# A two-layer streaming encoder: the first norm's squares kept apart, and the first seven-product unit's sums moved

**Trace summary.** How to read it: one execution, slowest core, us unless ns; L and a number is a source line. 1 busy time by engine, 2 the same in 40 slices (tenths; PEclk the granted TensorE clock), 3 DMA queues, 4 the chain that set the end, 5 groups by cost and what they waited for, 6 DMA issues and landing times.

```text
span 2115.6 us, 40337 instructions
## 1 busy us (share of the span) xinstructions
PE 2073.4 (98%) x14418; PEld 1936.3 (92%) x14418; DVE 1536.2 (73%) x3307; ACT 1161.2 (55%) x2565; POOL 529.4 (25%) x415
## 2 busy tenths in 40 slices
PE   8999999999999999999999999999999999999999
PEld 7998868888998999999999987788889989999999
DVE  5467877646848989898645678766477599898984
ACT  4236776566434666566432467665663356566652
POOL 1120030200021554445211200203000234544450
PEclk9999999999999999999999999999999999999999
DMA  5224224233330232222322331341424312222232
GB/s 195 92 85 139 90 79 134 78 94 131 124 120 31 78 103 71 90 76 92 109 99 83 116 117 68 102 139 60 148 78 130 110 44 77 91 75 95 71 105 76
DMA packets 95605, 205.97 MB, mean 97 GB/s; under 512 B 21232, under 2 KB 50544, under 8 KB 95088
## 3 DMA queue, kind: packets, MB, share of 16 engines
q1 hardware_dynamic: 95408, 203.40, 29.5%
HBM read 179.41 MB, written 23.95 MB: 96 GB/s over the span
## 4 chain that ended last, share of the span: by engine, by line
PE 78%; DVE 11%; ACT 4%; DVEq 3%; issue 2%; POOL 1%; DMA 0%; SPq 0%; ACTq 0%
PE ps L1092 15%; PE ps L1018 9%; PE ps L1579 9%; PE ps L1581 9%; PE ps L1580 9%; PE ps L1038 7%; PE ps L1104 5%; DVE op_lo L2764 3%; PE ps L1269 2%; PE ps L1289 2%; PE ps L1165 2%; PE ps L1210 1%; DVEq L2239 1%; PE ps L1383 1%; DVEq L2845 1%
## 5 line engine op out<-in xcount | busy, mean ns | idle before, releaser
L2246 DVE TENSOR_TENSOR w_lo<-raw,w_hi 128x1024 fp32r<-128x1024 f32 (+4 forms) x128 | 146.0, 1141 | 168.3 <-ACT w_hi L1625 163.8
L1092 PE MATMUL ps<-h_hi,w_hi 128*128 128x320 f32 x768 | 246.0, 320 | 0.0
L1092 PE MATMUL ps<-h_hi,w_lo 128*128 128x320 f32 x768 | 237.3, 309 | 0.0
L1092 PE MATMUL ps<-h_lo,w_hi 128*128 128x320 f32 x768 | 237.2, 309 | 0.0
L1625 ACT ACTIVATE w_hi<-raw 128x1024 fp32r<-128x1024 f32 (+4 forms) x128 | 125.8, 983 | 197.2 <-PE ps L1018 115.1
L2199 POOL TENSOR_TENSOR rsq<-ssq,mhalf 128x12 f32<-128x12 f32 (+3 forms) x56 | 117.0, 2090 | 418.8 <-DVE ssq L2358 359.2
L1579 PE MATMUL ps<-th_hi,op_hi 128*128 128x320 f32 x640 | 202.2, 316 | 15.0 <-DVE part L2832 15.0
L2764 DVE TENSOR_TENSOR op_lo<-w_sums,op_hi 128x512 fp32r<-128x512 f32 (+1 forms) x256 | 186.8, 730 | 17.0 <-ACT op_hi L1625 2.6
L1581 PE MATMUL ps<-th_hi,op_lo 128*128 128x320 f32 x640 | 199.1, 311 | 0.0
L1580 PE MATMUL ps<-th_lo,op_hi 128*128 128x320 f32 x640 | 199.0, 311 | 0.0
L1625 ACT ACTIVATE op_hi<-w_sums 128x512 fp32r<-128x512 f32 (+1 forms) x256 | 147.6, 588 | 89.1 <-PE ps L1581 75.7
(11 more groups left out here) (415 smaller groups left out, 6211.2 us busy)
## 6 DMA issues: line engine op xcount, KB each, us to landing
raw<-in_weights SPq DMA_DIRECT2D x176, 512.0 KB, 3.5
raw<-in_weights SPq DMA_DIRECT2D x72, 384.0 KB, 3.0
gates<-gst SPq DMA_DIRECT2D x72, 160.0 KB, 1.8
g<-gates SPq DMA_DIRECT2D x12, 960.0 KB, 6.8
ktb<-in_cache_fox_kt SPq DMA_DIRECT2D x16, 384.0 KB, 4.7
vc<-in_cache_fox_v SPq DMA_DIRECT2D x16, 384.0 KB, 3.7
out_y_t<-x_sb SPq DMA_DIRECT2D x12, 320.0 KB, 2.2
raw<-in_weights SPq DMA_DIRECT2D x8, 416.0 KB, 3.1
```

Source lines behind the costliest of these rows:

```text
L1092: mm = pe.matmul(ps[:, 5, 0:HALF], w[:, kk * P:(kk + 1) * P], h_pair[x][:, kk, half * HALF:(half + 1) * HALF], start=kk == 0 and n == 0, s ...
L2246: return dve.tensor_tensor(low[:, 0:width], raw[raw_slot(c)][:, 0:width], high[:, 0:width].bitcast(F32), ALU.subtract)
```

**Starting point.**

| | before |
|---|---|
| time, median of 3 (lowest to highest) | 2116.78 us (2116.57 to 2119.43) |
| profiled execution: time, span | 2117.41 us, 2115.6 us |
| TensorE busy | 2073.4 us (98%) |
| VectorE busy | 1536.2 us (73%) |
| ScalarE busy | 1161.2 us (55%) |
| GpSimd busy | 529.4 us (25%) |
| first scaled tile of the first norm begins (VectorE) | 20.31 us |
| first product of the projection begins (TensorE) | 23.03 us |
| TensorE idle, put down to VectorE's sums of products, whole span | 15.0 us in 22 waits, the longest 4.2 us |

**Task.**

```python
def _rms(x, g):
    xf = x.astype(jnp.float32)
    y = xf * lax.rsqrt(jnp.mean(xf * xf, axis=-1, keepdims=True) + EPS) * g.astype(jnp.float32)
    return y.astype(x.dtype)

def _layer(x, past, p):
    ...
    h = _rms(x, p['norm_mix'])
    (fq, fk, fv, fg, bq, bk, bv, iq, ik, iw, cqa, ckva, ckpe) = jnp.split(
        h @ p['w_in'], _split_points(IN_SPLITS), axis=-1)
    ...
    h2 = _rms(x, p['norm_ffn'])
    gt, up = jnp.split(h2 @ p['w_ffn_in'], 2, axis=-1)
    x = x + (jax.nn.silu(gt) * up) @ p['w_ffn_out']
```

**Modification.** In the first norm of layer 0 each of the eight squares gets a buffer of its own, so that ScalarE no longer waits for sums. VectorE now adds up the first part (in place of GpSimd), and the second part's sums over tiles and partitions are made by TensorE, in eight steps of three matmuls, which stand behind the first and the second chunk of the projection's first part. The second part's spread moves from behind the third chunk to behind the fourth. The copies of the bias table move from the start of VectorE's program into the norm, fewer unread products stand in TensorE's, and some high and low halves change places. In the first unit of seven products (of both layers), VectorE adds products 1 and 2 ahead of the low half of operand 6 instead of behind the next unit's first operands, and GpSimd begins the next unit's weight sums after operand 5 instead of operand 3.

```diff
squares, square_sum, diag = home("squares", [P, 2, NTOK], F32, "sg"), home("square_sum", [P, NTOK], F32, "ff_act0"), home("diag", [P, TT, P], F32, "ff_act1")
+        first_squares = home("first_squares", [P, KD, NTOK], F32, "act")
         raw += [home(f"raw{k}", [P, 1024], F32, "rx", 4096 * (k - 2)) for k in (2, 3)]
...
         x_in, y_out = sig("x_in", 16 * KD), sig("y_out", 16 * KD)
-        squared, square_summed, first_summed = sig("squared", 4 * KD), sig("square_summed", 4 * (KD - 2), -(KD - 2)), sig("first_summed")
+        squared, square_summed, first_summed = sig("squared", 4 * KD), sig("square_summed", 4 * (KD - 2), -2 * (KD - 2)), sig("first_summed")
         ln_summed, ln_sum, ln_root, diag_made, ln_spread = (sig(n, 4) for n in ("ln_summed", "ln_sum", "ln_root", "diag_made", "ln_spread"))
...
                     pe.wait_ge(squared.sem, squared.at(L, 2 * KD * q + square_at(first, KD - 1, p) + 1))
-                    if first and p:
+                    if first:
                         pe.wait_ge(first_summed.sem, KD - 2)
...
                         pe.wait_ge(square_summed.sem, square_summed.at(L, 2 * (KD - 2) * q + summed_at(first, KD - 2, p) + 1))
+                    last_squares = first_squares[:, KD - 1, :] if first else squares[:, 1, :]
                     for n, t in enumerate(PART_TILES[p]):
-                        for k, rows in enumerate((square_sum[:, t * P:(t + 1) * P], squares[:, 1, t * P:(t + 1) * P])):
+                        for k, rows in enumerate((square_sum[:, t * P:(t + 1) * P], last_squares[:, t * P:(t + 1) * P])):
                             mm = pe.matmul(ps[:, norm_banks(q, L, p)[0], 2 * n:2 * n + 2], rows, cst("ones", 0, 2), start=k == 0, stop=k == 1)
                     mm.then_inc(ln_summed.sem, 1)
+
+                def first_sums(steps):
+
+                    for k in steps:
+                        pe.wait_ge(squared.sem, square_at(True, k, 1) + 1)
+                        for n, t in enumerate(PART_TILES[1]):
+                            mm = pe.matmul(ps[:, 3 + n, 0:2], first_squares[:, k, t * P:(t + 1) * P], cst("ones", 0, 2), start=k == 0, stop=k == KD - 1)
+                    if steps[-1] == KD - 1:
+                        mm.then_inc(ln_summed.sem, 1)
...
                 if L == 0:
-                    unread_products(7)
+                    unread_products(2)
                     norm_sum(0, 0)
-                    unread_products(8)
+                    unread_products(4)
                     norm_spread(0, 0)
...
                             row_part(k, GROUPS[0][1], h_pair, 2 * k, k == 0, k == 3, PROJ_BANK[t], t)
-                        if (p, k) == (0, 0):
+                        if (p, k) in ((0, 0), (0, 1)) and L == 0:
+                            first_sums(range(4 * k, 4 * k + 4))
+                        if (p, k) == (0, 0) and L:
                             norm_sum(0, 1)
-                        if (p, k) == (0, 2):
+                        if (p, k) == (0, 2 if L else 3):
                             norm_spread(0, 1)
...
                         act.wait_ge(x0_in[4 * p + k // 2].sem, 16)
-                    elif q:
+                        act.activation(first_squares[:, k, PARTS[p]], x_sb[:, k, PARTS[p]], ACT.Square, scale=D ** -0.5).then_inc(squared.sem, 1)
+                        return
+                    if q:
                         act.wait_ge(x_added.sem, x_added.at(layer, n + 1))
...
                     if k >= 2:
-                        if first and p:
-                            act.wait_ge(first_summed.sem, max(1, k - 2))
-                        else:
-                            act.wait_ge(square_summed.sem, square_summed.at(layer, 2 * (KD - 2) * q + summed_at(first, max(1, k - 2), p) + 1))
+                        act.wait_ge(square_summed.sem, square_summed.at(layer, 2 * (KD - 2) * q + summed_at(first, max(1, k - 2), p) + 1))
                     act.activation(squares[:, k % 2, PARTS[p]], x_sb[:, k, PARTS[p]], ACT.Square, scale=D ** -0.5).then_inc(squared.sem, 1)
...
                         square(0, k, 0)
+                    first_part(0)
                     for k in range(4):
-                        square(0, k, 1)
-                    first_part(0)
-                    for k in range(4, KD):
                         square(0, k, 1)
...
                         norm_hi(0, 0, k)
-                        if k in (1, 5, 7):
-                            first_part({1: 1, 5: 2, 7: 3}[k])
+                        if k < 4:
+                            square(0, 4 + k, 1)
+                        if k in (1, 3, 5):
+                            first_part((k + 1) // 2)
                 for k in range(KD):
...
                 if L == 0:
-                    sum_squares(0, 0, [(k, 0) for k in range(1, KD - 1)])
                     root(0, 0, 0)
...
                         pool.wait_ge(chunk_landed[raw_slot(c + u)].sem, chunk_landed[raw_slot(c + u)].at(L, 16 * LANDED[c + u]))
-                    pool.wait_ge(lo_made.sem, lo_made.at(L, made_by(s - 1, 3)))
+                    pool.wait_ge(lo_made.sem, lo_made.at(L, made_by(s - 1, 3 if s > 1 else 5)))
                     if s == 1:
...
         def _(dve):
-            dve.wait_ge(tab_done.sem, DH)
-            for h in (0, 2, 1, 3):
-                dve.tensor_copy(bvec[:, h, 0:SEQ], ps[:, h, :])
-            dve.tensor_copy(bvec[:, :, SEQ:NTOK], ps[:, 4, :].rearrange("p (h n) -> p h n", h=DH)).then_inc(tab_late.sem, 1)
             dve.wait_ge(norms_in.sem, 16)
...
                     src = ps[:, norm_banks(q, layer, p)[0], 0:2 * len(tiles)].rearrange("p (t e) -> p t e", e=2)[:, :, 0]
+                    if p and q + layer == 0:
+                        src = ps[:, 3:6, 0]
                     dve.tensor_scalar(lnss[:, tiles.start:tiles.stop], src, EPS, None, ALU.add).then_inc(ln_sum.sem, 1)
...
-                    a = square_sum[:, PARTS[1]]
-                    dve.wait_ge(squared.sem, square_at(True, k, 1) + 1)
+                    a = square_sum[:, PARTS[0]]
+                    dve.wait_ge(squared.sem, square_at(True, k, 0) + 1)
                     dve.drain()
-                    dve.tensor_tensor(a, squares[:, 0, PARTS[1]] if k == 1 else a, squares[:, k % 2, PARTS[1]], ALU.add).then_inc(first_summed.sem, 1)
+                    dve.tensor_tensor(a, first_squares[:, 0, PARTS[0]] if k == 1 else a, first_squares[:, k, PARTS[0]], ALU.add).then_inc(first_summed.sem, 1)
+
+                def table_out(h):
+
+                    dve.wait_ge(tab_done.sem, DH)
+                    dve.tensor_copy(bvec[:, h, 0:SEQ], ps[:, h, :])
                 if L == 0:
+                    for k in range(1, KD - 1):
+                        sum_first(k)
                     mean_square(0, 0)
-                    sum_first(1)
+                    table_out(0)
+                    table_out(2)
                     diagonal(0, 0)
-                    sum_first(2)
+                    table_out(1)
+                    table_out(3)
+                    dve.tensor_copy(bvec[:, :, SEQ:NTOK], ps[:, 4, :].rearrange("p (h n) -> p h n", h=DH)).then_inc(tab_late.sem, 1)
+                    scaled(0, 0, 0)
                     first_low(0)
-                    for k in (3, 4, 5):
-                        sum_first(k)
-                    scaled(0, 0, 0)
-                    sum_first(6)
                     for k in range(KD):
...
                         rest(0, 0, k)
-                        if k in (1, 5, 7):
-                            first_low({1: 1, 5: 2, 7: 3}[k])
-                mean_square(0, 1)
-                diagonal(0, 1)
+                        if k in (1, 3, 5):
+                            first_low((k + 1) // 2)
+                        if k == 5:
+                            mean_square(0, 1)
+                    diagonal(0, 1)
+                else:
+                    mean_square(0, 1)
+                    diagonal(0, 1)
                 scaled(0, 1, 0)
...
+                def product_sum(s, i, dst, a):
+
+                    dve.wait_ge(w_used.sem, w_used.at(L, used_by(s, i)))
+                    return dve.tensor_tensor(dst, a, ps[:, product_bank(s, i), 0:HALF], ALU.add).then_inc(part_made.sem, 1)
+
                 def operand_lo(s, i):
...
                 operand_lo(0, 5)
+                dve.wait_ge(first_out.sem, first_out.at(L, 1))
+                product_sum(0, 1, part[0][:, :], sg[:, 0, second])
+                dve.drain()
+                product_sum(0, 2, part[1][:, :], part[0][:, :])
+                dve.drain()
                 operand_lo(0, 6)
...
                     def summed(dst, a, i):
-                        dve.wait_ge(w_used.sem, w_used.at(L, used_by(s, i)))
-                        return dve.tensor_tensor(dst, a, at(i), ALU.add).then_inc(part_made.sem, 1)
+                        return product_sum(s, i, dst, a)
...
                             pair_total(m, 1)
-                        if i == 1:
+                        if i == 1 and s:
```

(2 more changed lines are left out.)

**Outcome.** New time over old: 1.0026, so close to no change.

| | before | after |
|---|---|---|
| time, median of 16 (lowest to highest) | 2117.34 us (2114.84 to 2120.68) | 2123.85 us (2120.08 to 2126.66) |
| ratio, 95% interval | | 1.0026 [1.0018, 1.0034] |
| span of the profiled run | 2115.6 us | 2124.1 us |
| projection's first product | 23.03 us | 19.14 us |
| second part's first product, idle time ahead of it | 36.10 us, 0.84 us | 43.05 us, 2.94 us |

The account below looks back on a forecast made before the run. TensorE was taken to bound the kernel. The norm's terms, -3 + 4 + 2 + 1, gave about +4 us and the two layers' units -1.5 us: 2116.8 + 4 - 1.5 = 2119.3 us, range 2110 to 2124.

Parts of the forecast that it names:

- Earlier start of the projection: First norm: squares no longer wait for sums and fewer unread products stand ahead, so the first product starts about 3 us earlier.
- More work on TensorE: First norm: the second part's sums grow from six matmuls to twenty-four, 3.75 us more on TensorE, entered as +4 us.
- The uncovered spread: Second part's spread now follows the fourth chunk, nothing fills the wait: about 3 us more idling, entered as +2 us.
- Low clock: Ahead of the second part: the low clock may follow the spread's idling, about 1.4 us, entered as +1 us.
- more still at the low clock: Second part's twenty-four sums: would cost more than the 3.75 us of added work at the low clock; no size given.
- The first seven-product unit: Feed-forward, each layer: the 4.22 us gap closes but mostly reappears before product 6 or the next unit's fourth product; -0.7 us.

**Why the prediction was right in direction and short in size.**

The measured time, 2123.85 us, is 0.26% above the 2117.34 us of before, about 5.5 us. The forecast's sum, 2119.3 us, stood 2.5 us above the 2116.8 us of before that it started from: the right way, less than half the size, with "slower" given a chance of 0.32 and "within 0.2%" the larger one of 0.43. That the time still lies inside the range, 0.15 us below its upper end, is luck.

**The main cause is the second part's sums of squares, which the change gave to TensorE as twenty-four matmuls of two columns: their work, 4.0 us more than before, and the low clock that they bring.** Eighteen such matmuls added to the kernel before, with nothing else changed, made it slower by 0.34% [0.22%, 0.47%], about 7.2 us. The second cause is the spread of the second part's roots, moved behind the last chunk that could cover it. With the sums made 128 columns wide, and so without their low clock, the changed kernel took 1.0018 [1.0009, 1.0028] of the time before; with the spread moved back by one chunk instead, 1.0014 [1.0005, 1.0024]; with both, 0.9993 [0.9983, 1.0002]. So the low clock behind the sums is worth 0.08% or 0.21%, and the late spread 0.12% or 0.25%, by whether the other is still there; which of these two weighs more is not shown, but without both no loss is left. The work of the sums remains in that last kernel, and the projection's earlier start (3.4 us there) makes up for most of it.

Point by point, from the profiled runs, in which the norm lost 8.4 us:

- Earlier start of the projection, foretold as 3 us: right. 23.03 us became 19.14 us, 3.9 us.
- More work on TensorE, foretold as 4 us: right as to work. At the full clock twelve sums took 2.60 us, so twenty-four are 5.2 us instead of 1.25 us, 4.0 us more.
- The uncovered spread, foretold as about 3 us more idling but entered in the sum as 2 us: the sum had it right. The idle time ahead of the second part's first product went from 0.84 to 2.94 us, 2.1 us more. The spread moved back alone brought it to 0.86 us.
- Low clock, entered in the sum as about 1 us, behind the idling of the spread: this step failed. What the other terms leave is 8.4 + 3.9 - 4.0 - 2.1 = about 6.2 us. About 1.5 us of it stands where it was foretold: behind the 2.94 us of idling ten products follow each other at 0.32 us instead of 0.175 us. The Trainium skill, "TensorE: Matmul & The Clock Gate", section "Why this matters for your kernels", warns of idle gaps between bursts of matmuls; this trace agrees for the 2.94 us ahead of the second part (clock 0.57 from 44 to 48 us). Not every such gap did it: with only the feed-forward half changed, 3.55 us of idling ahead of the first product left the clock up, and there the measurement decides. The rest, about 4.7 us, stands over and behind the sums, for which the prediction named a low clock ("more still at the low clock") and put nothing into its sum. The clock fell at 20.3 us, ahead of the first sum, and stayed at half until about 30.4 us while TensorE was busy without a gap (busy 3.00 of 3.00 us from 23 to 26 and from 26 to 29 us, clock 0.50); before, it was back at 1.00 from 26 us on, 3 us after the first product. It fell once more at 33.9 us, just behind the second twelve sums (30.87 to 33.47 us) and again without a gap. The same number of matmuls in the same places, 128 columns wide, left the clock at 1.00 from 23 to 32 us, and the second part began 5.06 us earlier; part of that is luck, as the clock of that trace had risen just before the sums. How much a group of sums costs depends on the clock that it meets: in the trace with only the spread moved back the clock was up when the sums began, and the first group cost about 1.5 us of low clock behind it (3.72 us from its end to the next group, against 2.19 us with wide sums). An account that looks only at idle time misses this.
- The first seven-product unit, foretold as 0.7 us back per layer: the mechanism was right, the size was not; it gave less than 0.1 us. The second sum's wait of 4.22 us went, and 3.55 us came back before product 6, because the third sum still begins 13.7 us after the unit's first product. It waits for the next unit's low halves, these for GpSimd's weight sums, and the change holds GpSimd back by 2.9 us. This half of the change alone took 1.0001 [0.9992, 1.0011]. What the two early sums would give with GpSimd not held was not run.

The profiled runs differ by more than the ratio says (8.5 against 5.5 us): single executions of the changed kernel spread from 2120.08 to 2126.66 us, and the profiled one took 2125.88 us. One reason shows in the traces: the same instructions meet another clock in another execution. With only the feed-forward half changed, the norm is that of before, and yet its first products stood 0.175 us apart, behind 3.55 us of idling, where those of before stood 0.32 us apart, behind 2.92 us:

```profile
23.29 0.41 PE L1018 MATMUL ps<-wx_hi,h_hi 128*128 128x384 f32 x1 [3.55 <-DVE h_lo L2299]
23.54 0.34 PE L1018 MATMUL ps<-wx_hi,h_lo 128*128 128x384 f32 x1
23.71 0.34 PE L1018 MATMUL ps<-wx_lo,h_hi 128*128 128x384 f32 x1
```

How often each happens was not measured. So the figures of a single trace, the 4.7 us above among them, say where time goes, and the ratios of the medians how much it is.

Giving the sums back to VectorE was no full cure either: with six adds in VectorE's program and the spread left where the change put it, the kernel took 1.0013 [1.0004, 1.0023], since VectorE, which makes the operands, then held TensorE up for 2.4 us in three waits, and the spread stayed uncovered.

**What to carry to other kernels.**

Work that is moved to the bounding engine is priced at that engine's clock, and the work itself can lower the clock: a few us of two-column matmuls halved the pace of the wide products behind them. Where such sums must stand on TensorE, make them wide, which was free here (2.59 us for twelve instead of 2.60), and look at what the clock does behind them. When a wait is removed, look for the next one in the same chain: two sums made early gave nothing because the third, which ended the stretch, waited for an engine that the same change held back.

**What the runs showed of the hardware.**

- A float32 matmul of 2 columns and one of 128 cost the same at the full clock: twelve took 2.60 us (30.87 to 33.47 us in the changed kernel) and 2.59 us (22.61 to 25.20 and 27.39 to 29.98 us with the sums made wide), 0.22 us each. The Trainium skill, "TensorE: Matmul & The Clock Gate", section "Back-to-back issue gap", says that in a stream of weight loads and matmuls both set the spacing; the equal times agree, as each of these matmuls loads its own weights.
- The clock's two levels (1.2 and 2.4 GHz) show as 0.32 and 0.175 us from one 384-column product to the next. It fell behind narrow matmuls without idle time, and behind 2.94 us without work; 3.55 us without work, in the trace with only the feed-forward half changed, did not lower it.
- The granted-clock column can be 1.00 where the pace says half: in the trace of the wide sums the products from 19.05 to 22 us follow each other at 0.32 us while the column shows 1.00. At the start of a trace, go by the distance between products.
- VectorE's subtractions slow down beside GpSimd's sums: the low half of 1280 elements took 2.58 us beside them and 1.49 us with GpSimd held, one of 512 elements 1.78 and 0.69 us. The first line is from the trace of before, the second from that of the changed kernel:

```profile
672.36 2.58 DVE L2757 TENSOR_TENSOR th_lo<-hx,th_hi 128x1280 fp32r<-128x1280 f32 x1
...
680.78 1.49 DVE L2777 TENSOR_TENSOR th_lo<-hx,th_hi 128x1280 fp32r<-128x1280 f32 x1
```

  The Trainium skill, "SBUF — State Buffer", section "Who interferes with whom", says that a VectorE instruction with two SBUF inputs contends with a GpSimd instruction that reads SBUF; the trace agrees. An add with one operand in PSUM took 0.47 us both with GpSimd idle (at 680.13 us in the trace of before) and beside it (at 678.83 us).
